# Where projection quarters stand among the mixing slots of a chunked two-head-group encoder layer

## The chip, the cores and the metric

The kernel runs on all 8 cores of one Trainium2 chip, in one launch and without communication between cores. A run's time is the device time of its slowest core in microseconds. Each core has a matrix engine (TensorE, PE in the rows), VectorE (DVE), ScalarE (ACT), GpSimd (POOL) and SyncE (SP), which only issues transfers here. Every engine works through its own list of instructions in the order written; semaphores tie the lists together.

## The reference

One layer for 2048 tokens of width 1024, in float32:

```
h = rmsnorm(x); proj = h @ w_in
o_hg = HGRN2 mixing of q, f, i, g          (4 heads, key and value dim 128, chunks of 64)
o_rw = RWKV-7 mixing of r, k, v, w, a, g   (8 heads of 64, delta rule, low-rank decay and a)
x = x + concat(o_hg, o_rw) @ w_out
h = rmsnorm(x); x = x + (silu(h @ w1) * (h @ w3)) @ w2
out = rmsnorm(x)
```

Both mixers are recurrences over the tokens. The kernel evaluates them in chunks of 64: the delta rule of RWKV-7 needs the inverse of a unit triangular 64x64 matrix per head and chunk.

## The kernel before

Each core is to deliver 256 tokens. Its input is shifted so that its own tokens are the last ones; it computes the states of all tokens before them itself. Work falls in two stages: `recur` (projection and mixing, up to some 940 us) and `feed` (output projection and FFN), which the change does not touch.

**Projection.** The 2048 tokens are 4 blocks of 512. Channels of a block are projected in tiles of 128 channels by 512 tokens. Each product is three passes of matmuls over hi and lo halves of both operands (lines 73 to 75, `three_passes`). A projection step `s` (16 of them, `s = 4b + p`) makes the tiles k, v, f, i of channel group p, each in four quarters (`k0` to `k3`, ...), a quarter being six matmuls of 128x512. The parts of a step are listed by `project_slots(s)`: `first`, k0 to i3, 17 in all. At a block's begin (p = 0) eight more stand ahead: `n0 d0 n1 d1 n2 d2 n3 d3`, where n_j splits a quarter of the normalised input `hT` into hi (ScalarE) and lo (VectorE), and d_j is a quarter of the LoRA tile `dwda`. With a part go the other engines' pieces: ScalarE's exponentials and logarithms, VectorE's products and scans, the split of the next weights (`weights_up_to`, lines 63 and 68), GpSimd's kp and ak, SP's stores to the scratch `s_rw`, `s_hg` and loads. The part `i0` makes beta, `i2` and `i3` end in `kt`. After step 15 three own steps (`s` = 16 to 18) project dg, r, q, g for the core's own tokens, a whole product per part; `own_begun(w - 1)` and `own_ended(w - 2)` stand with the product of tile w.

**Mixing.** A step n mixes 128 tokens. It is written as 20 slots, the `STEADY` list below; in slots of step n the products for the tokens n, n+1 and n+2 are interleaved. `turn`, `turn1`: transposes of the loaded values and keys, copied out by ScalarE (`r_uv`, `r_bk`, `r_ktok`, `r_itok`) and VectorE. `sc0`, `sc1`: score products, then a copy by ScalarE (`r_at`) and a mask by VectorE (`r_sc`); behind sc1 VectorE makes the first matrix of the inverse, six instructions. `y2 z2 y4 z4 ... y32 z32`: the doublings of the inverse; a y is copied by ScalarE (`r_ys`), a z is selected and transposed by VectorE (two `r_ts`, three transposes into `r_pb`). `r`, `u`, `n`: the recurrence itself for the two chunks. sc0 waits for the `r_ts` of z8. sc0 of a block's first tokens waits for the keys of that block (`load_a`, issued at z8 once all stores of the block landed, beta's last).

```
STEADY = "sc0 turn r0 turn1 sc1 u0 y16 n0 z16 y2 r1 z2 y32 y4 u1 z4 z32 y8 n1 z8"
```

**The order.** The loop runs n from -6 to 15 and does, in slot after slot of n, the mixing of the slot's name and the projection parts of step s = n + 6 that `slots(n)` gives to that slot: it spreads the parts evenly over the slots. TensorE takes the slot's mixing first and then its parts; ScalarE, VectorE, GpSimd and SP take the parts first. A block's first steps are thus n = -2, 2 and 6 (s = 4, 8, 12) and, without mixing, n = -6; the last ones n = 1, 5, 9 (and -3). From n = 14 on the slots are those of `FULL` and hold no parts.

Of the kernel before, what the change touches and what calls it, by code (L numbers as in the profile page):

```python
# [215 lines left out]
def recur(nc, dims, consts, A, S, channels, rows):  # L216
# [60 lines left out]
    NW = len(tiles)  # L277
    OWN_STEPS = 3
    own_names = [(kind + str(p)).replace("dg0", "dg") for _, kind, p, _ in tiles[W0:]]
    own_names += ["end0", "end1"]  # L280
    OWN_CUT = (0, 5, 10, 15)

    def project_slots(s):

        b, p = s // UNITS, s % UNITS
        if s < STEPS:
            norm = "n0 d0 n1 d1 n2 d2 n3 d3 " if p == 0 else ""
            return ("first " + norm + "k0 k1 k2 k3 v0 v1 v2 v3 f0 f1 f2 f3 i0 i1 i2 i3").split()
        if s >= STEPS + OWN_STEPS:
            return []  # L290
        own = own_names[OWN_CUT[s - STEPS]:OWN_CUT[s - STEPS + 1]]
        return ["first", "store"] + own if s == STEPS else own
# [18 lines left out]
    def mix_slots(n):  # L311
        return FULL if n >= FIRST else STEADY

    def slots(n):

        ps = project_slots(n + LEAD)
        names = mix_slots(n)
        count = len(names) if n + LEAD < STEPS else len(names) - 3
        for i, name in enumerate(names):
            yield name, ps[len(ps) * i // count:len(ps) * (i + 1) // count]  # L320

    with ExitStack() as ctx:
        def sb(name, shape, dt=F32):
# [172 lines left out]
        def own_stores(w):  # L496

            return 16 * sum({"dg": 1, "r": 2, "q": 1, "g": 1}[kind] for _, kind, _, _ in tiles[W0:w])
# [30 lines left out]
        def _(sp):  # L529
# [25 lines left out]
            def own_store(w):  # L555

                _, kind, p, _ = tiles[w]
                if kind == "dg":
                    sp.wait_ge(GATE.sem, GATE.at(0, "sdg"))
                    store(S["sdg"], 0, to["s"], 0, OT).then_inc(st_own, 16)  # L560
                elif kind == "r":
                    sp.wait_ge(XDVE.sem, XDVE.at(p, "rk"))
                    store(S["rw"], p * 6 + 1, out_own["rh"], FIRST, OT).then_inc(st_own, 16)
                    store(S["rw"], p * 6 + 5, out_own["rk"], FIRST, OT).then_inc(st_own, 16)
                elif kind == "q":
                    sp.wait_ge(YDVE.sem, YDVE.at(p, "qt"))
                    store(S["hg"], p * 4, out_own["rh"], FIRST, OT).then_inc(st_own, 16)
                else:
                    sp.wait_ge(YDVE.sem, YDVE.at(p, "gs"))
                    store(S["hg"], p * 4 + 3, out_own["rk"], FIRST, OT).then_inc(st_own, 16)  # L570
# [92 lines left out]
            for n in range(-LEAD, NT):  # L663
                for name, ps in slots(n):
                    for q in ps:
                        project_slot(n + LEAD, q)
                    if n >= -3:
                        mix_slot(n, name)
                    prefetch_slot(n, name)

        @block.tensor
        def _(pe):
# [337 lines left out]
            for n in range(-LEAD, NT):  # L1010
                for name, ps in slots(n):
                    if n >= -2:
                        mix_slot(n, name)
                    for q in ps:
                        project_slot(n + LEAD, q)

        @block.scalar
        def _(act):
# [319 lines left out]
            make_exponentials(act)  # L1338
            for n in range(-LEAD, NT):
                for name, ps in slots(n):  # L1340
                    for q in ps:
                        project_slot(n + LEAD, q)
                    if n >= -2:
                        mix_slot(n, name)
                    if name == mix_slots(n)[-1] and FIRST - 1 <= n < NT - 1:

                        act.wait_ge(PROD.sem, PROD.at(NW - 1, "w"))
                        rows.split_hi(act, n - FIRST + 1, rows.raw)

        @block.vector  # L1350
        def _(dve):
# [391 lines left out]
            for n in range(-LEAD, NT):  # L1743
                if n == -2:
                    dve.wait_ge(masks_made, MASKS)
                    dve.tensor_copy(unit[:, :, :], eye[:, :].unsqueeze(1).broadcast_to([P, H, 64])).then_inc(unit_made, 1)
                    dve.transpose(lmt[:, :, :], lm[:, 1:5]).then_inc(unit_made, 1)
                    dve.wait_ge(unit_made, 2)
                for name, ps in slots(n):
                    for q in ps:  # L1750
                        project_slot(n + LEAD, q)
                    if n >= -2:
                        mix_slot(n, name)
                    if name == mix_slots(n)[-1] and FIRST - 1 <= n < NT - 1:
                        dve.wait_ge(PROD.sem, PROD.at(NW - 1, "w"))
                        rows.split_lo(dve, n - FIRST + 1, rows.raw)
# [566 lines left out]
```

## Time and profile before

| | |
|---|---|
| time, median of 2 runs | 1184.58 us (1184.54 to 1184.61) |
| time of the profiled execution | 1189.05 us |
| its span, slowest core (core 6) | 1187.2 us |
| spans of the eight cores | 1164.1 to 1187.2 us |
| mean granted TensorE clock, the two dies | 0.948 and 0.941 |
| TensorE busy | 1026.8 us (86%) |
| VectorE, ScalarE, GpSimd busy | 766.5, 585.3, 173.8 us |

The span runs from the first to the last instruction of one core; the time of the same execution is a little longer. All durations read from the trace belong to that one execution.

### The profile page before, as it was taken

Reading aid. Unit: us, or ns where it says so; the run is one execution under the profiler, and the core shown is the slowest. Engines: PE = TensorE matmul, PEld = TensorE weight load, DVE = VectorE, ACT = ScalarE, POOL = GpSimd, SP = SyncE. Lnnn points to the kernel's source line nnn. Section 1 sums busy time; section 2 is a strip of 40 time slices with the busy share of each in tenths; the row PEclk is TensorE's granted clock in tenths of the full one; section 3 lists DMA queues with packets and bytes.
Section 4 is the critical chain, followed back from the end, with each engine's and each line's share of the span. In section 5 each row is a group of like instructions: output and inputs, shape, how many; then the busy total and the mean of one; then the engine's idle time right before and its main releaser. Section 6 shows DMA issues by size and latency. Waiting matters only on the chain. (4 is left out here: it accounts for less than half of the span.)

```text
span 1187.2 us, 28888 instructions; the slowest of 8 cores (1164.1 to 1187.2 us)
## 1 busy us (share of the span) xinstructions
PE 1026.8 (86%) x12080; PEld 816.0 (69%) x12080; DVE 766.5 (65%) x1189; ACT 585.3 (49%) x1058; POOL 173.8 (15%) x246
## 2 busy tenths in 40 slices
PE   0899858999979899997999997786787699999997
PEld 0677646777756677776677776776676577888885
DVE  3777868777786676787867765674566455454453
ACT  3475636656544566564655655344334345244232
POOL 7123301212301131320201201000001200000000
PEclk9899979999989899998999998898879888999999
DMA  6455555635346444523535434455332196545520
GB/s 143 125 140 135 150 152 140 138 99 144 91 107 161 126 109 104 154 73 82 137 95 155 114 100 116 127 135 121 86 98 72 40 287 208 180 148 204 169 80 36
DMA packets 222320, 150.79 MB, mean 127 GB/s; under 512 B 29040, under 2 KB 212848, under 8 KB 222192
## 3 DMA queue, kind: packets, MB, share of 16 engines
q1 hardware_dynamic: 222192, 148.95, 46.3%
q8 instruction: 97, 1.59, 0.6%
q14 instruction: 31, 0.25, 0.1%
HBM read 120.48 MB, written 28.44 MB: 125 GB/s over the span
## 5 line engine op out<-in xcount | busy, mean ns | idle before, releaser
L73 PE MATMUL r_bank<-rows_hi,r_w_hi 128*128 128x512 f32 (+2 forms) x648 | 272.8, 421 | 35.5 <-ACT rows_hi L63 12.2
L74 PE MATMUL r_bank<-rows_lo,r_w_hi 128*128 128x512 f32 (+2 forms) x648 | 248.1, 383 | 0.0
L75 PE MATMUL r_bank<-rows_hi,r_w_lo 128*128 128x512 f32 (+2 forms) x648 | 247.9, 383 | 0.0
L73 PEld LDWEIGHTS r_bank<-rows_hi,r_w_hi 128*128 128x128 f32 x648 | 126.0, 195 | 70.8 <-issue 40.6
L68 DVE TENSOR_TENSOR r_w_lo<-rows_raw,r_w_hi 128x1024 fp32r<-128x1024 f32 x81 | 101.1, 1248 | 66.6 <-ACT r_w_hi L63 66.4
L75 PEld LDWEIGHTS r_bank<-rows_hi,r_w_lo 128*128 128x128 f32 x648 | 126.1, 195 | 24.0
L74 PEld LDWEIGHTS r_bank<-rows_lo,r_w_hi 128*128 128x128 f32 x648 | 126.6, 195 | 21.4 <-issue 4.5
L63 ACT ACTIVATE r_w_hi<-rows_raw 128x1024 fp32r<-128x1024 f32 x81 | 85.3, 1054 | 15.2 <-DMA rows_raw<-in_w_in_dram 15.2
L1024 ACT ACTIVATE r_ys<-r_bank 128x256 f32<-128x256 f32 x160 | 51.8, 376 | 78.6 <-PE r_bank L676 78.6
L73 PE MATMUL f_bank<-f_up_hi,f_hT_hi 128*128 128x512 f32 x176 | 73.4, 417 | 0.0
L676 PE MATMUL r_bank<-r_al,r_bk_ch 64*64 64x64 f32 x1024 | 28.1, 246 | 50.7 <-DMA r_bk_ch<-s_rw 28.7
L75 PE MATMUL f_bank<-f_up_hi,f_hT_lo 128*128 128x512 f32 x176 | 71.3, 405 | 0.0
L74 PE MATMUL f_bank<-f_up_lo,f_hT_hi 128*128 128x512 f32 x176 | 71.2, 404 | 0.0
L676 PEld LDWEIGHTS r_bank<-r_al,r_bk_ch 64*64 64x64 f32 x1024 | 23.6, 152 | 61.5 <-issue 30.8
L676 PEld LDWEIGHTS r_bank<-r_ts,r_at 64*64 64x64 f32 x2560 | 46.2, 137 | 26.5 <-issue 20.7
L63 ACT ACTIVATE f_mid_hi<-f_bank 128x256 fp32r<-128x256 f32 x22 | 8.4, 384 | 112.8 <-PE f_bank L2082 112.8
L1053 ACT ACTIVATE r_t_e<-r_t_e,prm 128x512 f32<-128x512 f32 x48 | 34.6, 721 | 53.9 <-DVE r_t_e L1436 53.9
L676 PE MATMUL r_bank<-r_ts,r_at 64*64 64x64 f32 x2560 | 56.8, 227 | 3.6 <-DVE r_ts L1371 3.0
L1371 DVE COPY_PREDICATED r_ts<-r_lmt,r_bank 128x256 f32<-128x256 int32 x128 | 49.3, 438 | 14.6 <-PE r_bank L676 14.5
L1024 ACT ACTIVATE r_uv<-r_bank 64x256 f32<-64x256 f32 x128 | 48.4, 378 | 20.5 <-PE r_bank L676 16.2
L68 DVE TENSOR_TENSOR f_up_lo<-f_up_raw,f_up_hi 128x4096 fp32r<-128x4096 f32 x11 | 48.7, 4426 | 14.9 <-ACT f_up_hi L63 14.9
L68 DVE TENSOR_TENSOR f_mid_lo<-f_bank,f_mid_hi 128x256 fp32r<-128x256 f32 x22 | 9.3, 424 | 74.8 <-ACT f_mid_hi L63 74.8
(280 smaller groups left out, 2079.8 us busy)
## 6 DMA issues: line engine op xcount, KB each, us to landing
rows_raw<-in_w_in_dram SPq DMA_DIRECT2D x81, 512.0 KB, 6.4
f_up_raw<-in_ffn_w_dram SPq DMA_DIRECT2D x22, 1024.0 KB, 9.9
channels<-in_x_t_dram SPq DMA_DIRECT2D x16, 512.0 KB, 8.3
s_rw<-r_out_bk SPq DMA_DIRECT2D x16, 512.0 KB, 5.4
r_hg_ch<-s_hg SPq DMA_DIRECT2D x16, 512.0 KB, 5.4
rows_raw<-in_ffn_w_dram SPq DMA_DIRECT2D x6, 1024.0 KB, 12.3
f_dn_raw<-in_ffn_w_dram SPq DMA_DIRECT2D x5, 1024.0 KB, 11.7
s_rw<-r_out_v SPq DMA_DIRECT2D x16, 256.0 KB, 3.9
```

Source lines behind the costliest of these rows:

```text
L63: return eng.activation(hi, raw, ACT.Copy)
L68: return eng.tensor_tensor(lo, raw, hi.bitcast(F32), ALU.subtract)
L73: eng.matmul(out, lhs[0], rhs[0], start=first, stop=False)
L74: eng.matmul(out, lhs[0], rhs[1], start=False, stop=False)
L75: return eng.matmul(out, lhs[1], rhs[0], start=False, stop=last)
L676: return pe.matmul(out, lhs, rhs, start=start, stop=stop, skip_group_check=True)
L1024: act.activation(dst, src, ACT.Copy, scale=scale).then_inc(s.sem, s.one(name))
L1053: act.activation(e, e, ACT.Ln, bias=column(prm, COL["one"])).then_inc(s.sem, s.one(ln))
L1371: dve.copy_predicated(ts[n % 2][:, half[g]], block_of_pairs, zbank(l, g)).then_inc(inv_dve(g, l).sem, inv_dve(g, l).one(f"T{l}"))
```

## The change

`slots(n)` gives no part to an even slot (sc0, r0, sc1, ...) and gives an odd slot the parts of two slots' width: with 17 parts in 20 slots turn gets `first`, turn1 k0 and k1, u0 k2 and k3, n0 v0, y2 v1 and v2, z2 v3 and f0, y4 f1, z4 f2 and f3, y8 i0 and i1, z8 i2 and i3. With 25 parts the odd slots get `first n0`, `d0 n1 d1`, `n2 d2`, `n3 d3 k0`, `k1 k2`, `k3 v0 v1`, `v2 v3`, `f0 f1 f2`, `f3 i0`, `i1 i2 i3`. ScalarE and VectorE take a slot's mixing ahead of its parts, as TensorE does already. GpSimd and SP keep the parts first.

```diff
         for i, name in enumerate(names):
-            yield name, ps[len(ps) * i // count:len(ps) * (i + 1) // count]
+            yield name, ps[len(ps) * (i - 1) // count:len(ps) * (i + 1) // count] if i % 2 else []
...
 (scalar, and the same in vector)
                 for name, ps in slots(n):
+                    if n >= -2:
+                        mix_slot(n, name)
                     for q in ps:
                         project_slot(n + LEAD, q)
-                    if n >= -2:
-                        mix_slot(n, name)
```

## Rows read from the trace of the kernel before

**Rows 1.** The page, part 1: busy time, share, instructions by engine.

```profile
PE 1026.8 (86%) x12080; PEld 816.0 (69%) x12080; DVE 766.5 (65%) x1189; ACT 585.3 (49%) x1058; POOL 173.8 (15%) x246
```

**Rows 2.** Busy time in stretches of 50 us, clock, DMA share, GB/s.

```profile
500.00:550.00 50.00, 43.27 (x606) 32.80 (x606) 39.48 (x65) 28.40 (x55) 7.24 (x10) 0.93 0.35 89
...
600.00:650.00 50.00, 48.78 (x717) 36.85 (x712) 34.54 (x63) 29.37 (x64) 7.07 (x10) 1.00 0.43 114
...
750.00:800.00 50.00, 40.20 (x756) 37.41 (x758) 32.70 (x64) 20.11 (x44) 1.32 (x2) 0.93 0.53 139
```

**Rows 3.** Waits of TensorE over the span: us, times, longest.

```profile
PE r_bank L676 <- DMA r_bk_ch<-s_rw: 28.7, 4, 9.0
PE r_bank L676 <- DVE r_ts L1371: 19.4, 16, 4.4
...
PE r_bank L676 <- ACT r_ys L1024: 8.1, 10, 2.1
...
PE r_bank L73 <- DVE r_out_own_rh L1439: 4.0, 2, 2.8
```

**Rows 4.** TensorE's timeline, steps n=7 and 8: start, us, instructions, idle before.

```profile
597.31 0.69 PE L676 MATMUL r_bank<-r_al,r_bk_ch 64*64 64x64 f32 x32 [0.69 <-DVE r_ts L1371]
...
649.29 0.50 PE L73 MATMUL r_bank<-rows_hi,r_w_hi 128*128 128x512 f32 x1
...
650.88 0.68 PE L676 MATMUL r_bank<-r_ry,r_pb 64*64 64x64 f32 x16
...
659.46 0.69 PE L676 MATMUL r_bank<-r_ts,r_at 64*64 64x64 f32 x32
660.09 0.50 PE L926 MATMUL r_bank<-r_xa,r_a_hi 128*128 128x512 f32 x1
...
670.08 0.69 PE L676 MATMUL r_bank<-r_ts,r_at 64*64 64x64 f32 x32
670.60 0.64 PE L676 MATMUL r_bank<-r_ry,r_pb 64*64 64x64 f32 x16
```

**Rows 5.** Timeline of all engines, end of step n=8.

```profile
672.79 0.75 DVE L1591 SCALAR_TENSOR_TENSOR r_t_kk<-r_t_k,prm,r_t_ln 128x512 f32<-128x512 f32 x1 [1.68 <-ACT r_t_ln L1049]
...
684.00 0.68 DVE L1439 TENSOR_TENSOR r_out_kt<-r_out_kt,r_t_qq 128x512 f32<-128x512 f32 x1
...
684.60 0.76 DVE L1371 COPY_PREDICATED r_ts<-r_lmt,r_bank 128x256 f32<-128x256 int32 x2
...
685.51 0.69 PE L676 MATMUL r_bank<-r_al,r_bk_ch 64*64 64x64 f32 x32 [1.18 <-DVE r_ts L1371]
...
688.05 1.58 ACT L1024 ACTIVATE r_uv<-r_bank 64x256 f32<-64x256 f32 x4
```

**Rows 6.** Timeline, from step n=5 to n=6: the store behind beta, sc0.

```profile
529.51 0.37 SPq L552 DMA_DIRECT2D s_rw<-r_out_al  x1
...
540.85 1.13 PE L676 MATMUL r_bank<-r_al,r_bk_ch 64*64 64x64 f32 x32 [6.40 <-DMA r_bk_ch<-s_rw]
```

**Rows 7.** Timeline of ScalarE and VectorE, block's first step n=2.

```profile
341.88 1.05 ACT L63 ACTIVATE rows_hi<-channels 128x1024 fp32r<-128x1024 f32 x1
...
350.50 0.42 DVE L1356 TENSOR_TENSOR r_sc<-r_bank,mk 128x256 f32<-128x256 f32 x1
...
353.74 1.22 DVE L68 TENSOR_TENSOR rows_lo<-channels,rows_hi 128x1024 fp32r<-128x1024 f32 x1
```

**Rows 8.** TensorE's timeline: first matmuls behind idle stretches.

```profile
160.31 0.77 PE L73 MATMUL r_bank<-rows_hi,r_w_hi 128*128 128x512 f32 x1 [2.83 <-ACT rows_hi L63]
...
181.64 0.69 PE L676 MATMUL r_bank<-r_ys,r_unit 64*64 64x64 f32 x32 [2.12 <-ACT r_ys L1024]
...
340.33 1.13 PE L676 MATMUL r_bank<-r_al,r_bk_ch 64*64 64x64 f32 x32 [7.04 <-DMA r_bk_ch<-s_rw]
...
368.33 0.77 PE L921 MATMUL r_bank<-r_xw,r_w_hi 128*128 128x512 f32 x1 [1.30 <-issue]
...
400.16 1.13 PE L676 MATMUL r_bank<-r_al,r_bk_ch 64*64 64x64 f32 x32 [4.39 <-DVE r_ts L1371]
```

More of the change, by code:

```diff
@@ L1749, in _ @@
                 for name, ps in slots(n):
+                    if n >= -2:
+                        mix_slot(n, name)
                     for q in ps:
                         project_slot(n + LEAD, q)
-                    if n >= -2:
-                        mix_slot(n, name)
                     if name == mix_slots(n)[-1] and FIRST - 1 <= n < NT - 1:
```

## The prediction, made before the changed kernel was run

> **What bounds the kernel now.** The page's totals first [rows 1]: TensorE is busy for 86% of the span, VectorE for 65%, ScalarE for 49%. The busy time by 50 us says where: in the middle of a block of 512 tokens TensorE has no slack (48.8 of 50), where a block begins it loses some 6 us, and in the own steps (750 on) it is far from full [rows 2]. The waits name the losses: the load of stored keys at a block's begin, VectorE's selection r_ts at a step's begin, and smaller ones on ScalarE's copies [rows 3]. So in the mid-block steps what counts is what TensorE issues and the one wait per step; at block begins, the path from ScalarE and VectorE to the next quarter; in own steps, latency. The profiled execution took 1189.05 us (span 1187.2), 4.5 over the median of 1184.58. I sum changes against 1189.05 and take 4.5 off at the end.
>
> **Joints.** A quarter is six matmuls, 1.40 us at their pace, yet from its first matmul to the next mixing part pass 1.59 us, and 32 matmuls of 64x64 take 0.62 before a quarter but 0.52 before another part of the same shape (y4 before u1) [rows 4]. A projection stretch between two mixing parts so costs 0.29 in joints. In a mid-block step (17 parts in 20 slots) the change merges sc1 with u0, z16 with y2, r1 with z2, y32 with y4, z32 with y8, n1 with z8, r0 with turn1. The last two differ in shape and keep most of a joint. Counted in this way 1.3 us per step goes; bounds 0.8 and 2.0. The Trainium skill, "TensorEngine Tiling (Array Packing)", Key Properties, says that a change of tiling mode drains TensorE; the 0.1 us rows agree, and by that rule alone all seven merges would give up to 2.0 us.
>
> **The step's begin.** Now sc0 waits 1.18 us for z8's r_ts, which VectorE takes up behind kt, the last work of the i parts [rows 5]. With mixing first, r_ts comes before the two last i parts, and that wait goes: 1.2 us, with 0.26 that turn1 waited for ktok. But the work passed over gets later. From y2's start, by the durations of the rows: ScalarE must copy y32, y4 and u1 ahead of the logarithm of f2, so 1/|kk| is there at +16.1. Then VectorE runs kk 0.79, alpha 0.61, kappa 1.69, z32's selection 0.67, cap 0.35, beta 0.60, a weight split 1.13, n1's state 0.79, z8's five 2.05, i2 2.55, ScalarE's exponential 0.67 and kt 0.68: kt ends at +28.7 where it now ends at +25.2 [rows 4, 5]. Of that 3.5, 1.6 is the quarter v1, which now follows y2; 1.9 is real. TensorE is at the next sc0 at +25.6, but ScalarE's copy for it stands behind the exponential of i3 (about +28.0), then come four r_uv copies (1.58) and two of 0.5. turn1 needs the fourth r_uv copy and has no k0 ahead of it any more, so it ends at +31.5, with 1.9 us of new waits (from all gone, 0, to 3, if the splits slip too). Queued behind the exponential on ScalarE are the copies and then the split of v; for them wait turn1, k0 and sc1. Per mid-block step: -1.3 -1.4 +1.9 = -0.8. The Trainium skill, "TensorE: Matmul & The Clock Gate", Architectural detail, calls ScalarE's and VectorE's queues strict FIFO; the rows agree, as r_ts is selected only behind kt [rows 5]. This is the rule that speaks against the change: by it the next step's copies stand behind i3's exponential (the sum above, -0.8 a step); could they pass it, the step would gain 2.7.
>
> Six full steps of that kind give -5. The three last steps of a block (n = 1, 5, 9) give only -0.5 each, -1.5, since their next sc0 waits for the keys: beta, its store and its load take 11.3 us from 529.5 to 540.85 [rows 6]. Beta comes after z32's selection now and after z4's five; I get it at the same distance from v1 as before (bounds 1 earlier, 2 later), so that sc0 does not move.
>
> **A block's first step.** Its 25 parts put n0 (split of hT) into turn's slot, n1 with d0, n2 with d2 behind sc1 and u0, n3 with d3 and k0 behind y16 and n0. Each d waits for ScalarE's hi (1.05) and VectorE's lo (1.23). Now hi0 is issued at 341.88, straight behind the copy at, 1.6 us after sc0's start [rows 7, 8]. After the change turn's six copies, out_i (0.5) and a weight split come ahead of it (the last two are done during the keys' wait today): hi0 ends 7.4 us after sc0's start and lo0, behind another split, 8.9; TensorE is there at 5.8: 3.1 us. For d2 VectorE's chain of sc1 comes first: it starts 0.8 after sc1 and lasts 3.2 [rows 7], lo2 ends at +5.2, TensorE is there at +2.0: 3.2 us. For d3 copies, hi3, the state and lo3 leave 2.4 us. Today these three cost 0.9 together. Idle stretches of 2.8 and 4.4 us were followed by matmuls at half the clock, one of 2.1 us was not [rows 8]; a half-speed stretch costs 1.3 to 2.4 us. I add two of 1.3 and, as the LoRA chain again makes v0 wait but z2 no longer, take off 1.0: +9.1 up to v0 (bounds 5 and 12). From v0 to turn1's end now pass 38.2 us for n=2 (with the wait of 4.4, the half clock behind it, and that at 368.33 [rows 8]) and 32.1 for n=6, whose next sc0 waits only 0.69 [rows 4] and has no half clock (2.4 us) behind it. By the new order I get 31.6 and 31.4: n=2 is +9.1 -6.6 = +2.5, n=6 is +9.1 -0.7 = +8.4. In n=-2, which has only sc0, sc1 and y2 to z8, d2 waits 4.7 instead of d3's 3.1 and hi0 comes 1.5 later: +1.8 with what it gets back. Together +12.7.
>
> **Own steps, n=10 to 12.** Whole products stand there, most of them one slot later than before. From q1 on a product waits for VectorE's own_ended of two tiles back, in the same slot; with mixing ahead it waits for z2's five or ScalarE's copies first. Such waits now sum to 4.0 us on r_out_own_rh alone [rows 3]; six products by about 1 us more is +6, less 4 for waits of y, z and sc0 on r_ts and r_ys that mixing first shortens: +2, bounds -4 and +7. No DMA of SP passes another: the mixing's loads stand at u0, n0, y2 and z8, all odd slots, behind the parts of their slot, and parts only move from an even slot to the odd one behind it or stay. GpSimd likewise takes parts first in its slot, before and after; kp and ak are in time for kappa and beta, as in the sum above; should ak slip, beta and sc0 of a block slip by the same. Steps before n=-2 have no mixing: 0. From n=13 on no projection is left: 0.
>
> **Sum:** -5 -1.5 +12.7 +2 = +8; 1189.05 + 8 - 4.5 = **1192.5**.
>
> **Rivals.** (a) *VectorE keeps up.* If f2's logarithm is not late, no new wait stands at the step's begin and the nine steps give 2.7 each, -24; with block begins at their low bound (+5) and own steps at 0 the time is about 1166 to 1174, say 1171. For it: VectorE is idle for 1.68 us ahead of kk now [rows 5]. Against: this hole is a wait for ScalarE, which gets copies to do ahead of it. (b) *Block begins lose the clock throughout.* Where every one of d0, d2, d3 waits over about 2.8 us, each is followed by half speed: three more such stretches of 1.6 in each of the three first steps is +14; with the own waits at +7 and nothing gained in mid-block: 1184.6 + 12.7 + 14 + 7 = 1218, slower by over 2%. It decides from waits of 2.8 us; d0 and d2 are over it by my sum, d3 under it. (c) *The keys' load absorbs all.* In every block the end is set by beta plus 11.3 us, and if beta alone follows the old pace, the loss in the first step is made up by a shorter wait and nothing is left of either: 1184.6. Against it: the losses of n=2 and n=6 shift beta too. (d) *The change doesn't do what it says*: for own steps of 5 to 7 parts there is no pair; all other steps do pair. No price of its own.
>
> **How the numbers follow.** Forecast 0.5, (a) 0.2, (c) 0.17, (b) 0.13. The range takes in the middle of (a), the own steps' bounds and the forecast with its two full block begins at 12 instead of 9.1, a late beta (2 us, three times) and own steps at +7: 1168 to 1211. It leaves out (b) and the lower tail of (a), less than 0.2 together. A measurement of this kernel tells 2% from no change, so 1161 and 1208 divide: faster 0.06, same 0.79, slower 0.15.
>
> **What would show it.** After: in a mid-block step no wait of sc0 on r_ts, but one of TensorE of 1 to 2 us between r0 and turn1's end on r_uv or r_ktok; sc0 to sc0 43.2 us where it is 44.1 (two steps in 88.2 [rows 4, 5]); waits on rows_lo of about 3 us three times in each block's first step, with 0.63 us matmuls behind two of them; the keys' wait unchanged within 1 us. Wrong would make it: a step of 42 us or less (a), or block first steps over 66 us from sc0 to sc0 (b; now 59.8 for n=2 [rows 8] and 56.5 for n=6 [rows 4, 6], by my sum 62 for both).

## The result, and the profile after

| | before | after |
|---|---|---|
| time, median | 1185.68 us (10 runs) | 1233.86 us (11 runs) |
| profiled execution | 1189.05 us | 1231.76 us |
| span, slowest core | 1187.2 us | 1229.9 us (core 4) |
| TensorE, VectorE, ScalarE busy | 86, 65, 49% | 84, 63, 48% |

The ratio is 1.0407 (95% interval 1.0382 to 1.0431): slower by 48 us. Forecast were 1192.5 us and a range of 1168 to 1211. TensorE's busy total of the profiled core has not moved (1026.8 us in [rows 1], 1027.7 now); so as a net the 43 us between the two spans are waits. Within that total two things cancel, as the windows below show: TensorE spends less on changing between kinds of work, and more on stretches at a lower granted clock (mean 0.937 before, 0.913 now). In some executions the cores of one die run at a lower granted clock and take longer, so beside the ratios below stands the *clean span*: the median core span of those dies whose clock was within 0.012 of the kernel's best, 1169 to 1171 us for the kernel before and 1218.9 for the one after. The waits of TensorE after, as in [rows 3] (us, times, longest):

```profile
PE r_bank L676 <- DMA r_bk_ch<-s_rw: 31.8, 4, 8.6
PE r_bank L692 <- ACT r_uv L1024: 25.6, 9, 3.9
...
PE r_bank L73 <- DVE rows_lo L68: 16.9, 9, 4.7
...
PE r_bank L73 <- DVE r_out_own_rh L1439: 10.0, 3, 4.3
...
PE r_bank L676 <- DVE r_ts L1371: 7.9, 6, 2.4
PE r_bank L73 <- DVE r_out_own_rk L1508: 7.4, 3, 2.8
...
PE r_bank L676 <- ACT r_ys L1024: 2.7, 6, 0.6
```

The second row was 1.1 us, once, before; it is the one that grew most. L692 is turn1, the last transposes of a step's begin. The waits on r_ts fell by 11.5 us and those on r_ys by 5.4; that they would fall was forecast. The begin of a mid-block step (n=4), out of the timelines of TensorE, ScalarE and VectorE; sc0, the selection r_ts and the r_uv copies of the kernel before stand in [rows 5] (there at the end of n=8):

```profile
464.29 0.69 PE L676 MATMUL r_bank<-r_al,r_bk_ch 64*64 64x64 f32 x32
...
466.89 0.63 PE L676 MATMUL r_bank<-r_nst,r_al 64*64 64x64 f32 x16
470.47 0.88 PE L692 MATMUL r_bank<-ident,r_bk_ch 128*128 128x128 f32 x4 [2.94 <-ACT r_uv L1024]
471.57 1.12 PE L825 MATMUL r_bank<-ident,r_hg_ch 128*128 128x128 f32 x4 [0.23 <-ACT r_ktok L1024]
```

```profile
462.38 0.82 ACT L1238 ACTIVATE r_t_dx<-r_t_e,prm 128x512 f32<-128x512 f32 x1
467.95 0.63 ACT L1049 ACTIVATE r_t_qq<-r_t_dm 128x512 f32<-128x512 f32 x1 [4.75 <-DVE r_t_dm L1456]
...
468.84 1.57 ACT L1024 ACTIVATE r_uv<-r_bank 64x256 f32<-64x256 f32 x4
```

```profile
463.38 0.76 DVE L1371 COPY_PREDICATED r_ts<-r_lmt,r_bank 128x256 f32<-128x256 int32 x2
...
467.22 0.69 DVE L1456 TENSOR_TENSOR r_t_dm<-r_t_cs 128x512 f32<-128x512 f32 x1
```

Read it backwards. turn1 waits 2.94 us for the fourth r_uv copy. That copy stands behind i3's exponential (r_t_qq). ScalarE is idle for 4.75 us ahead of this exponential, since VectorE writes its input r_t_dm only at 467.22, behind z8's selection (463.38) and i2. sc0 itself no longer waits. So the wait on r_ts at the end of a step has become a longer one at the begin of the next, with copies that had been ready to go queued behind an idle instruction. I call this the handover.

Lengths of the steps in us, from sc0 to sc0 on TensorE's timeline; the lower rows belong to the experiments below:

| n | -1 | 0 | 1 | 2 | 3 | 4 | 5 | 6 | 7 | 8 | 9 |
|---|---|---|---|---|---|---|---|---|---|---|---|
| before | 39.3 | 44.1 | 50.9 | 59.8 | 46.3 | 44.1 | 50.3 | 56.5 | 44.1 | 44.1 | 49.2 |
| after | 41.3 | 45.7 | 54.9 | 66.6 | 45.8 | 45.5 | 56.2 | 62.6 | 44.8 | 44.7 | 52.6 |
| r1_mid | 35.9 | 45.6 | 54.7 | 59.5 | 42.2 | 45.5 | 55.9 | 56.0 | 41.0 | 44.9 | 53.2 |
| r2_first | 43.6 | 44.1 | 50.8 | 66.4 | 48.7 | 44.1 | 50.5 | 61.9 | 48.1 | 44.1 | 48.4 |
| x1_i3_later | 35.9 | 41.1 | 51.1 | 65.4 | 41.0 | 41.1 | 51.5 | 65.2 | 41.0 | 41.0 | 49.2 |
| y1_best | 38.3 | 41.1 | 51.0 | 56.4 | 41.1 | 41.1 | 51.3 | 56.8 | 41.0 | 41.0 | 47.6 |
| y3_first_mix_first | 35.9 | 41.0 | 50.8 | 73.1 | 41.0 | 41.0 | 50.9 | 69.1 | 41.0 | 41.0 | 47.7 |
| y4_first_pairs | 35.9 | 41.1 | 50.5 | 69.0 | 41.1 | 41.1 | 50.9 | 69.2 | 42.1 | 41.0 | 47.6 |

### The profile page after: what moved, and what is told of

The parts are those of the page before. It is cut to its first block and busy times, and to the rows that moved or that the text cites. A ratio compares the mean times of both kernels' runs of the same rounds, so it can differ in the third digit from the quotient of the medians.

```text
span 1229.9 us, 28887 instructions; the slowest of 8 cores (1206.9 to 1229.9 us)
## 1 busy us (share of the span) xinstructions
PE 1027.7 (84%) x12080; PEld 831.3 (68%) x12080; DVE 773.1 (63%) x1189; ACT 584.4 (48%) x1058; POOL 181.0 (15%) x246
## 5 line engine op out<-in xcount | busy, mean ns | idle before, releaser
L73 PE MATMUL r_bank<-rows_hi,r_w_hi 128*128 128x512 f32 (+2 forms) x648 | 277.3, 428 | 63.0 <-DVE rows_lo L68 16.9
L74 PE MATMUL r_bank<-rows_lo,r_w_hi 128*128 128x512 f32 (+2 forms) x648 | 256.9, 396 | 0.0
L75 PE MATMUL r_bank<-rows_hi,r_w_lo 128*128 128x512 f32 (+2 forms) x648 | 256.3, 395 | 0.0
L73 PEld LDWEIGHTS r_bank<-rows_hi,r_w_hi 128*128 128x128 f32 x648 | 132.9, 205 | 99.4 <-issue 69.3
L75 PEld LDWEIGHTS r_bank<-rows_hi,r_w_lo 128*128 128x128 f32 x648 | 132.3, 204 | 25.7
L74 PEld LDWEIGHTS r_bank<-rows_lo,r_w_hi 128*128 128x128 f32 x648 | 132.9, 205 | 24.8 <-issue 4.6
L68 DVE TENSOR_TENSOR r_w_lo<-rows_raw,r_w_hi 128x1024 fp32r<-128x1024 f32 x81 | 101.5, 1254 | 65.4 <-ACT r_w_hi L63 64.8
L68 DVE TENSOR_TENSOR f_up_lo<-f_up_raw,f_up_hi 128x4096 fp32r<-128x4096 f32 x11 | 48.7, 4425 | 14.9 <-ACT f_up_hi L63 14.9
L676 PE MATMUL r_bank<-r_ts,r_at 64*64 64x64 f32 x2560 | 53.5, 224 | 4.4 <-DVE r_ts L1371 3.7
L1812 POOL COPY r_carry<-r_m_k 128x1 f32<-128x1 f32 x20 | 4.6, 230 | 341.5 <-ACT r_m_k L1059 326.6
```

What stands on the lines that cost most here:

```text
L68: return eng.tensor_tensor(lo, raw, hi.bitcast(F32), ALU.subtract)
L73: eng.matmul(out, lhs[0], rhs[0], start=first, stop=False)
L74: eng.matmul(out, lhs[0], rhs[1], start=False, stop=False)
L75: return eng.matmul(out, lhs[1], rhs[0], start=False, stop=last)
L676: return pe.matmul(out, lhs, rhs, start=start, stop=stop, skip_group_check=True)
L1812: pool.tensor_copy(column(carry, c), mm_[:, BLOCK:BLOCK + 1]).then_inc(own.sem, own.one(after))
```

## The experiments

Each ratio is to the kernel before, with its 95% interval; the kernel after is at 1.0407. The diffs are shortened, and some of their lines tell in words what was changed.

**Each edit alone.** First the change taken apart into its two edits, and the second edit into its two engines.

```diff
 e1_pairs_only: only this edit
-  yield name, ps[len(ps) * i // count:len(ps) * (i + 1) // count]
+  yield name, ps[len(ps) * (i - 1) // count:len(ps) * (i + 1) // count] if i % 2 else []
 e2_mix_first_only: only mix_slot ahead of project_slot, on ScalarE and VectorE
 e3_pairs_scalar, e4_pairs_vector: pairs, and that order on one of the two engines
```

> The quarters stand in pairs as in the change; ScalarE and VectorE take a slot's projection parts ahead of its mixing, as before. Order theory (the loss of 48 us comes from the mixing that goes ahead of the parts: splits, the logarithm of f2 and the exponential of i3 get late, and the next step's r_uv copies with them): ratio 0.99 to 1.00 to the kernel before, and turn1's wait for r_uv in a mid-block step at 1 us or less. Pairs theory (two quarters at a time leave TensorE with nothing to issue where ScalarE's and VectorE's work for both is in a row, whatever their order): ratio 1.03 to 1.04, the block's first step from sc0 to sc0 65 us or more. Joint theory (each edit alone is cheap, the quarters' distance and the order only cost together): 1.00 to 1.01 here and in the run with the order alone.

> The quarters stand one in a slot as before; ScalarE and VectorE take a slot's mixing ahead of its parts. Order theory: ratio 1.03 to 1.04, turn1 waits 2 us or more for r_uv or a quarter waits for its split. Pairs theory: 0.99 to 1.00, as r_ts comes ahead of i3 and sc0 no longer waits 1.2 us. Joint theory: 1.00 to 1.01.

> Pairs, and only ScalarE takes the mixing first; VectorE takes parts first. Order theory on ScalarE (its y and u copies stand ahead of the logarithm of f2 and of hi splits): 1.03 to 1.04, turn1's wait stays near 3 us. Order theory on VectorE (its selections stand ahead of kk, alpha, kappa, beta): here 1.00 to 1.01, and turn1's wait falls to 1 us. Pairs theory: same as the run with the pairs alone, 1.03 to 1.04.

> Pairs, and only VectorE takes the mixing first; ScalarE takes parts first. Order theory on ScalarE: 1.00 to 1.01. Order theory on VectorE: 1.03 to 1.04 with turn1's wait near 3 us. Pairs theory: 1.03 to 1.04 as in the run with the pairs alone.

| | ratio (95%) | clean span |
|---|---|---|
| e1_pairs_only | 1.0616 (1.0588 to 1.0644) | 1243.2 |
| e2_mix_first_only | 1.0497 (1.0458 to 1.0536) | 1227.8 |
| e3_pairs_scalar | 1.0628 (1.0600 to 1.0656) | 1243.6 |
| e4_pairs_vector | 1.0697 (1.0659 to 1.0735) | 1253.6 |

By the ratio all four missed what every theory expected: each part alone costs more than the whole. The edits mend each other. Only single signs of the theories came true: with the pairs alone the blocks' first steps n=2 and n=6 take 69 us (pairs theory: 65 or more), with the order alone quarters wait for their splits (order theory). Among the largest waits of TensorE with the pairs alone (e1_pairs_only, core 7), and with the order alone (e2_mix_first_only, core 1):

```profile
PE r_bank L676 <- ACT r_ys L1024: 50.8, 35, 5.2
PE r_bank L676 <- DVE r_ts L1371: 33.8, 31, 2.4
```

```profile
PE r_bank L73 <- DVE rows_lo L68: 21.4, 8, 4.7
PE r_bank L676 <- DVE r_ts L1371: 20.5, 13, 2.9
...
PE r_bank L73 <- issue: 14.9, 6, 5.6
```

With pairs and the parts first, two parts' work stands ahead of each copy of the inverse, and TensorE waits 66 times on r_ys and r_ts, 84.6 us in all (before 26 times, 27.5 us). Taking the mixing first on ScalarE alone leaves r_ts (55.7 us, 32 times), on VectorE alone it leaves r_ys (59.0 us, 39 times): the chain goes through both engines in turn, and the order helps only if both have it.

**Each kind of step alone.** The whole change, in some steps only.

```diff
+  even, both = ps[i-th share], ps[pair]
+  yield name, (both if i % 2 else []) if n in (...) else even
...
+  mixing first on ScalarE and VectorE if n in (...), else parts first
```

> Pairs and mixing first in the mid-block steps alone (n = -5, -4, -1, 0, 3, 4, 7, 8), all other steps as before. Local theory (each step loses what the traces of before and after show between its own begin and the next: here +5.7 us over n = -1, 0, 3, 4, 7, 8): ratio 1.005. The prediction's sum for these steps: -5 us, 0.996. Keys theory (a step's late chain of VectorE is passed on to the block's last step, whose end waits for beta, its store and its load): up to 1.01, with the wait for keys longer by 1 us or more per block.

> The change in the first step of each block alone (n = -6, -2, 2, 6). Local theory: +17 us, 1.015. The prediction's sum: +12.7 us, 1.011. Keys theory (nothing but the block's last step matters, what is lost at a block's begin shortens the wait for keys at its end): 1.00 to 1.005.

> The change in the last step of each block alone (n = -3, 1, 5, 9). Local theory: +13 us, 1.011. The prediction's sum: -1.5 us, 0.999. Keys theory: beta there comes 4.6 us later behind sc0 than before and its store and load take 1.3 longer, so +4 to +6 us per block, 1.011 to 1.015, and by this run alone most of the loss of the mid-block lines too.

> The change from n = 10 on alone (the own steps and the last mixing steps). Local theory: +7.5 us, 1.006. The prediction's sum: +2 us, 1.002. If the four runs of this batch add up to 1.036 to 1.045 the parts are independent; if they add up to clearly more, a step in the new order gains from a neighbour in the same order, and if to less, the parts make each other worse.

| | ratio (95%) | clean span | against 1169.3 | forecast |
|---|---|---|---|---|
| r1_mid | 1.0137 (0.9832 to 1.0441) | 1177.7 | +8.4 | -5 |
| r2_first | none | 1200.1 | +30.8 | +12.7 |
| r3_last | 0.9936 (0.9836 to 1.0036) | 1168.5 | -0.8 | -1.5 |
| r4_own | 0.9996 (0.9871 to 1.0120) | 1176.9 | +7.6 | +2 |

The four add up to +46.0, near to the +49.6 of the whole, so the four kinds of step are nearly independent. The ratios alone decide little: r1_mid's interval holds both -5 and +8.4 us, r4_own's both +2 and +7.6, and r2_first has no ratio. What decides is where in the table of steps the loss stands. r1_mid has n=3 in the new order behind an n=2 in the old one: 42.2 us, 4.1 less than before. n=4, new behind new, takes 45.5; and n=5, *old* behind new, takes 55.9 instead of 50.3. In r2_first the old-order n=3 and n=7, behind a new n=2 and n=6, lose 2.4 and 4.0. So a large part of a step's loss comes from the one ahead of it. The first transposes of turn1 that show it, n=3 and n=4 of r1_mid, and n=3 of r2_first:

```profile
404.72 0.66 PE L693 MATMUL r_bank<-ident,r_bk_ch 128*128 128x128 f32 x4
...
448.30 0.97 PE L693 MATMUL r_bank<-ident,r_bk_ch 128*128 128x128 f32 x4 [2.94 <-ACT r_uv L1025]
```

```profile
422.84 0.96 PE L693 MATMUL r_bank<-ident,r_bk_ch 128*128 128x128 f32 x4 [2.78 <-ACT r_uv L1025]
```

r3_last, the last steps alone, costs nothing, near the prediction's -1.5: neither the keys theory nor the local one holds. What n=1, 5 and 9 lose in the whole change comes in with the step before them. r4_own came out where the local theory put it (+7.5).

**The handover, taken away.** i3's exponential and kt move behind the next step's copies; nothing else of the change is touched. x5 goes the other way and gives the last slot its old order back. x2 gives the splits of a block's first step theirs.

```diff
 x1_i3_later, ScalarE and VectorE (not at a block's end)
-  elif name == "i3": (exponential | kt)
+  elif name == "i3" and not late(s): ending(s)
...
+  if name == "turn" and late(n + LEAD - 1): ending(n + LEAD - 1)    # behind mix_slot(n, "turn")
 x2_n_parts_first: in slots with n0 to n3, the parts up to it go ahead of mix_slot
 x5_z8_parts_first: in slot z8, all parts go ahead of mix_slot
```

> The whole change, but ScalarE's exponential of i3 and VectorE's kt stand behind the next step's copies of turn instead of at the end of their own step (not at the end of a block). Handover theory (turn1 waits 2.2 to 3.9 us for r_uv in each step that follows a step in the new order, since the copies are queued behind i3's exponential, which waits for VectorE's dm): these nine waits, 25.6 us in all, go to under 5 us, ratio to the kernel before 1.015 to 1.025 instead of 1.041. Rival (the copies are late for another reason, or r0's scores, now behind kt, take the wait over): waits stay, on r_uv or on r_sc, ratio 1.035 to 1.045.

> The whole change, but in a block's first step ScalarE and VectorE take the parts up to n0 to n3 (the splits of hT) ahead of the slot's mixing. Splits theory (a block's first step loses because the splits stand behind the mixing): waits on rows_lo and ahead of n0 fall by 4 us or more in each of three steps, ratio 1.025 to 1.032. Rival (the cost is that n_j and d_j now stand in one slot, so that nothing covers the splits, in whatever order): ratio 1.037 to 1.045, rows_lo waits of 2 to 3 us stay.

> The whole change, but in the last slot of a step (z8) ScalarE and VectorE take the parts i2 and i3 ahead of z8's selections, as before. Handover theory: turn1's waits for r_uv shrink to 1 us or less, but sc0 waits 2 to 4 us for r_ts, so nothing is gained: 1.035 to 1.05. If the last slot's order is the cost and not merely moves it: 1.015 to 1.03.

| | ratio (95%) | clean span |
|---|---|---|
| x1_i3_later | 1.0073 (0.9940 to 1.0205) | 1176.1 |
| x2_n_parts_first | 1.0301 (1.0121 to 1.0482) | 1210.5 |
| x5_z8_parts_first | 1.0443 (1.0113 to 1.0774) | 1218.8 |

By the clean spans x1_i3_later takes 42.8 of the 49.6 us away, more than the handover theory expected (1.015 to 1.025): it had counted the waits and not the slower clock behind them. It stays 6.9 us above the kernel before. Its timeline at the same place (core 2, begin of n=4):

```profile
440.78 0.69 PE L679 MATMUL r_bank<-r_al,r_bk_ch 64*64 64x64 f32 x32
...
441.61 0.39 ACT L1027 ACTIVATE r_at<-r_bank 128x256 f32<-128x256 f32 x1 [1.93 <-PE r_bank L679]
...
442.10 1.58 ACT L1027 ACTIVATE r_uv<-r_bank 64x256 f32<-64x256 f32 x4
...
443.94 0.66 PE L695 MATMUL r_bank<-ident,r_bk_ch 128*128 128x128 f32 x4
...
444.68 0.63 ACT L1052 ACTIVATE r_t_qq<-r_t_dm 128x512 f32<-128x512 f32 x1
```

The r_uv copies are issued 1.3 us behind sc0's start instead of 4.6, turn1 has no wait, and the exponential still comes at 444.68, where it delays nothing. Two windows, step n=4 of the kernel after and of x1_i3_later, then (us, busy time of TensorE, its weight loads, VectorE, ScalarE, GpSimd with instructions, granted clock, DMA share, GB/s):

```profile
464.29:509.80 45.51, 42.34 (x643) 33.27 (x643) 33.61 (x58) 25.72 (x52) 9.67 (x9) 0.96 0.45 117
```

```profile
440.86:481.90 41.04, 40.78 (x646) 32.20 (x649) 33.61 (x58) 25.84 (x52) 9.67 (x9) 1.00 0.50 130
```

The handover costs 4.5 us a step: 2.9 are the wait, and 1.6 are TensorE's own time, since behind the idle stretch the granted clock is 0.96 in this step and 1.00 without it (the L825 transposes, L828 in x1_i3_later, take 1.12 us at the lower of its two levels, 1.2 GHz, and 0.66 at 2.4). The nine steps that follow a step in the new order are shorter by 3.4 to 5.4 us in x1_i3_later than in the kernel after, 38.6 in all. x5_z8_parts_first shows the other side, as the handover theory expected: one r_uv wait of 1.2 us is left on its core 5, and TensorE waits on r_ts again (38.3 us, 14 times), for the same time. i2 and i3 cost as much behind z8 as ahead of it; only in a place where nothing is waiting do they cost nothing. x2_n_parts_first gains 8.4 us of clean span; its waits on rows_lo stay (16.7 us), those of quarters on `issue`, which hold the wait of d0 for its splits, go down from 11.6 to 4.7 (core 1). That is nearer to the splits theory by the ratio and to its rival by the waits, so it settled neither.

**The version that beats both, and what is in it.** x4_mid_last has the change in mid-block and last steps alone, with i3's end later; y1_best is the same kernel run again, and the base for three variants.

```diff
 x4_mid_last, y1_best: new order and pairs if n < 10 and n not in (-6, -2, 2, 6); i3's end later
 y2_spread:            the base, quarters one in a slot as before
 y3_first_mix_first:   the base, and mixing first in n = -2, 2, 6 (quarters spread there)
 y4_first_pairs:       the base, and pairs in n = -6, -2, 2, 6 (parts first there)
```

> The change in the mid-block and last steps of a block alone (first steps and own steps as before), with i3's exponential and kt behind the next step's copies of turn. If the handover is all that mid-block steps lose, each gains the 3.4 to 4.1 us that n = -1, 3 and 7 gained where only the mid-block steps had the new order: -12 to -20 us, ratio 0.983 to 0.990, and a step of 40 to 41 us from sc0 to sc0. If VectorE or ScalarE becomes the bound behind it: 0.995 to 1.005 and steps of 43 us or more with new waits on r_ts, r_ys or r_sc.

> The kernel of x4 again, with more rounds, as the base of this batch: the change in the mid-block and last steps alone, i3's exponential and kt behind the next step's copies of turn. By the median span of undisturbed dies x4 is at 1151.9 us against 1169.2 before: ratio 0.985, steps of 41.0 to 41.1 us in mid-block. If that was luck of a chip: 0.995 to 1.0.

> The base, but with the quarters spread one in a slot as before: mixing first and i3 later alone. The prediction's term for the joints (1.3 us per step, bounds 0.8 and 2.0) says: mid-block steps of 41.9 to 43.1 us, +12 us over the nine steps, ratio to the kernel before 0.995. If the gain is all in the order: 41.1 and 0.985. If a spread quarter leaves new waits (for selections or splits): 43.5 us or more, above 1.0.

> The base, with mixing first in the block's first step too (quarters spread there, i3 of it later as well). Order theory for the first step (the splits of hT stand behind copies and selections): n = 2 and n = 6 get 4 us or more longer than the 56.5 of the base, ratio 1.00 or above. Pairs theory (n_j and d_j in one slot): under 1.5 us longer, ratio 0.985 to 0.99.

> The base, with pairs in the block's first step too, its parts ahead of the mixing. Pairs theory: n = 2 and n = 6 take 5 us or more longer than the 56.5 of the base, with waits on rows_lo of 2 to 3 us: ratio 1.00 or above. Order theory: under 1.5 us longer, 0.985 to 0.99.

| | ratio (95%) | clean span |
|---|---|---|
| x4_mid_last | 0.9788 (0.9474 to 1.0102) | 1151.9 |
| y1_best | 0.9749 (0.9661 to 0.9837) | 1152.2 |
| y2_spread | 1.0166 (1.0091 to 1.0241) | 1184.2 |
| y3_first_mix_first | 1.0163 (1.0084 to 1.0241) | 1176.7 (one die) |
| y4_first_pairs | none | 1183.8 |

y1_best is faster than both kernels: its whole interval lies under 1, though it leaves open whether by 2% or more. By the clean spans it gains 17.3 us on the kernel before, 1.5%, and its mid-block steps take 41.0 to 41.1 us. x4_mid_last and y1_best came out as expected. y2_spread says what the pairs are worth once the handover is gone: 32 us, and it landed where new waits had been expected (a ratio above 1.0, steps over 43.5 us). Step n=7 of y2_spread (core 5) and the same stretch of work in y1_best (core 1):

```profile
640.00:684.00 44.00, 42.71 (x644) 32.29 (x642) 32.10 (x60) 25.67 (x55) 7.10 (x10) 1.00 0.47 121
```

```profile
600.50:641.50 41.00, 40.75 (x644) 32.19 (x643) 31.98 (x60) 25.72 (x56) 7.88 (x10) 1.00 0.52 130
```

The same 644 matmuls at the same granted clock take 1.96 us less where quarters stand in pairs: the joints. The other 1.0 us is the wait on r_ts, 1.3 in y2_spread's step, against 0.25 on r_ktok. That wait does not go with the order alone: with spread quarters i2 stands in slot n1, ahead of z8. Only the pair i2, i3 in one slot gets z8's selection ahead of both.

The joints are thus only a part of the 32 us. In n=4 the same two kernels differ by 4.3 to 6 us: it takes 41.1 in y1_best and 45.4 to 47.0 on the eight cores of y2_spread (n=7 takes 44.0 on all eight). Here is core 5 of y2_spread:

```profile
464.54:511.53 46.99, 44.29 (x643) 33.72 (x643) 33.72 (x58) 25.91 (x52) 8.88 (x9) 0.96 0.46 119
```

The wait of the next sc0 on r_ts is 2.7 us there instead of 1.3, and the granted clock 0.96. One thing that n=4 has and n=7 has not is a long GpSimd instruction. VectorE's `cap` (L1436, a clamp in part i0, just ahead of beta) takes 0.41 us in n=7 of the kernel after. It takes 1.95 in its n=3 and ends 0.3 us behind GpSimd's sum over `r_squares`:

```profile
457.80 2.84 POOL L1778 TENSOR_TENSOR r_sums<-r_sums,r_squares 128x1024 f32<-128x1024 f32 x1
...
458.98 1.95 DVE L1436 TENSOR_SCALAR r_t_e<-r_t_e 128x512 f32<-128x512 f32 x1
```

The same stands in n=-1, 0 and 4 of the kernel after, and in n=-1, 0, 3 and 4 of y2_spread. In n=3 and 4 of the kernel before, cap starts shortly before that sum ends and takes 0.56 to 0.57 us. In y1_best cap is as long (1.94 us in n=3 and 4), but TensorE does not wait for it there. That GpSimd's instruction holds up cap, and cap the selection, is read from these times; no run moved either of them.

The block's first step is 8.4 to 9.0 us longer in x1_i3_later than in y1_best, 12.6 and 12.4 longer with the pairs alone (y4_first_pairs), 16.7 and 12.3 with the order alone (y3_first_mix_first). So each theory's own sign came true, and neither edit is the sole cause: each lengthens the first step by itself, and both together (x1_i3_later) lengthen it less than either. TensorE's waits on rows_lo are 21.4 us (8 times) in y3_first_mix_first (core 7). In y4_first_pairs (core 3) the pairs bring waits on r_ys with them:

```profile
PE r_bank L680 <- ACT r_ys L1028: 17.5, 13, 4.8
PE r_bank L73 <- DVE rows_lo L68: 16.9, 8, 4.7
```

How much of the first step's loss belongs to the distance of n_j from d_j, and how much to the mixing ahead of n_j, was not separated further.

## Why the prediction was wrong

The steps of the prediction, each against what the runs showed:

- **Joints, -1.3 us a step** (bounds 0.8 to 2.0): mechanism right, size small. It is 1.96, over seven joints 0.28 each, close to the 0.29 of [rows 4]. I had left the two merges whose shapes differ (n1 with z8, r0 with turn1) most of a joint; the total says that they lose it too, though no run takes them singly. The Trainium skill, "TensorEngine Tiling (Array Packing)", Key Properties, says that a change of tiling mode drains TensorE. The windows of y2_spread and y1_best agree with the 2.0 us that I had worked out for seven merges beside it.
- **sc0's wait on r_ts goes**: right (in n=4 from 1.19 to 0). Together with the joints the gain is 3.05 us a step (44.1 to 41.05 in x1_i3_later), forecast 2.7.
- **The new wait at the step's begin, +1.9: this is the step that failed.** The place and the chain were named as they came out (ScalarE's copies for turn1 behind i3's exponential, that behind VectorE), but the price was 4.5 us in n=4, and 4.3 on the mean of nine. Two terms were mis-sized. The first is the wait. The exponential ends 4.3 us behind sc0's start, where I had put it at 2.4, and turn1 waits 2.9. Of the 1.9 us between, 0.7 is sc0, which comes earlier (+24.9 from y2's start instead of +25.6), and 1.2 is VectorE: I priced cap at 0.35, and it took 1.95 us. Where cap is short (n=7 and 8) the exponential ends 3.3 us behind sc0's start and turn1 waits 2.5 and 2.4. The second is the half clock behind the wait, 1.6 us, on which I had put nothing. My reading of [rows 8] for it was wrong too: the row at 368.33 there is at half speed behind a wait of only 1.30 us. The upper bound of 3 us held for eight of the nine waits (the longest is 3.9) and for none of the nine prices. The order of ScalarE's queue is what makes it a loss: moved behind the copies, the exponential costs nothing (x1_i3_later). The Trainium skill, "TensorE: Matmul & The Clock Gate", Architectural detail, calls this queue strict FIFO, and this trace agrees.
- **Whom the handover meets.** I charged it in a sum that came out at -0.8 per mid-block step and -0.5 per last step. In the last steps nothing is gained that could be set against it, as their end waits for the keys: 12.6 us from the store at 553.35 to sc0 at 565.98, against 11.3 in [rows 6]. They lost 4.0, 5.9 and 3.4 us, 13.3 in all, forecast -1.5; with the handover gone 0.2, 1.2 and 0. The claim that "sc0 does not move" there failed. Beta did come later behind its own sc0 (509.80 and 553.3 in n=5, before 490.57 and 529.5), by 4.6 us, but that is about what the handover costs at the begin of the same step.
- **Block's first steps, +12.7**: in their own length +17.2 in the kernel after (4.3, 6.8, 6.1; forecast 1.8, 2.5, 8.4). The waits were sized well: in n=6, 3.0 ahead of d0, 3.16 of d2, 2.45 of d3, forecast 3.1, 3.2 and 2.4. Half speed (0.77 us for the first matmul instead of 0.47) stands behind the last two, and not behind d0's, so the limit of 2.8 us on which rival (b) hung did not hold: full speed follows 2.84 us, half speed 2.45. These steps hand over too. In the whole change that is among the nine; alone (r2_first) they cost 30.8 us, some 11 of which stand in the steps behind them.
- **Own steps, +2** (bounds -4 and +7): the change there alone gave +7.6 by the clean span, just beyond the upper bound (its ratio, 0.9996 with an interval from 0.9871 to 1.0120, doesn't tell the two apart). The waits on own products grew from 7.4 to 17.4 us (r_out_own_rh from 4.0 to 10.0, r_out_own_rk from 3.4 to 7.4), where I had allowed 6; 7.6 less these 10 would leave 2.4 given back by y, z and sc0, where I had 4.

The first matmuls of d0 and d3 in n=6 of the kernel after, the one at full and the other at half speed:

```profile
574.81 0.47 PE L73 MATMUL r_bank<-rows_hi,r_w_hi 128*128 128x512 f32 x1 [2.84 <-issue]
...
590.32 0.77 PE L73 MATMUL r_bank<-rows_hi,r_w_hi 128*128 128x512 f32 x1 [2.45 <-DVE rows_lo L68]
```

Together, from the table of steps: nine handovers that cost 38.6 us instead of 17.1, +21.5; last steps that gain nothing where I had counted 2.4 each and lose 1.4 in x1_i3_later, +8.6; first steps 17.2 instead of 12.7, +4.5; own steps 6.7 (from the sc0 of n=10 at 734.73 and 770.72 to the ends of the spans) instead of 2, +4.7; mid-block steps that without the handover gain 20.9 in x1_i3_later instead of 16.2, -4.7. That is +34.6, against the 35 us that lie between the forecast +8 and the 43 of the two profiled executions. The handover is the largest term, and alone it would have brought the forecast to about 1214 us, out of the range.

Of the rivals, (a) describes what a mid-block step does when the handover is removed (a gain of 3.05, it said 2.7), but VectorE did not keep up; (b) had the right sign and the right size of the half clock (1.6 us), and the wrong place, as the clock was lost at nine step begins (granted clock 0.92 to 0.96 in these steps); (c) was wrong: a late begin is not absorbed by the keys' load, since beta itself is late with it. The chance of 0.15 for slower than 2% was too low for a sum in which one unproven term of 1.9 us was counted nine times and bounded by 3.

```profile
565.98 1.14 PE L676 MATMUL r_bank<-r_al,r_bk_ch 64*64 64x64 f32 x32 [8.51 <-DMA r_bk_ch<-s_rw]
```

This row of the kernel after, the sc0 of n=6, answers to that at 540.85 in [rows 6]: the wait for the keys became longer, 8.5 us instead of 6.4, where the prediction had it unchanged within 1 us.

## What to carry to other kernels

When the order of work on a shared in-order queue is changed, look at the last instruction before the boundary and ask whether it can be idle there: what counts is how long the queue stands before that instruction, and what ready work is behind it. Price a stall of the bounding engine as the wait and the slower clock behind it, and count in how many places it occurs before you trust a net of two terms. And when a reordering loses, try to move the one instruction that blocks before giving the reordering up: here moving two instructions took 42.8 of 49.6 us away, and with the new order kept only to the steps where it pays the kernel became 1.5% faster than before.

## What the runs showed that was not expected

- The two edits are each worse alone (1.062 and 1.050) than together (1.041); half of the second edit, on one engine, is no better than none of it (1.063 and 1.070).
- A joint between a projection stretch and a mixing part costs 0.28 us on average (1.96 us over seven of different shapes, at a granted clock of 1.00 in both windows).
- An idle stretch of 2.9 us in a step of 45.5 cost TensorE a further 1.6 us at a mean granted clock of 0.96.
- VectorE's cap took 0.41 us in n=7 and 1.95 in n=3, where a GpSimd instruction of 2.84 us ran beside it; cap ended 0.3 us behind it. On core 5 of y2_spread n=3 and 4, which have this pair, take 47.0 us, and n=7 and 8, which have not, 44.0.
